# The second matrix of each expert requested by ScalarE in its own DMA queue instead of by SyncE in the common one

### What does this kernel compute?

```python
def moe_ffn(x, w_router, b_router, w1, b1, w2, b2):
    xt = x.reshape(-1, d)
    logits = (xt @ w_router + b_router).astype(F32)
    top_val, top_idx = lax.top_k(logits, TOP_K)          # TOP_K = 4
    top_w = jax.nn.softmax(top_val, axis=-1)
    comb = jnp.einsum("nk,nke->ne", top_w, jax.nn.one_hot(top_idx, N_EXPERTS, dtype=F32))
    out = jnp.zeros((xt.shape[0], d), F32)
    for e in range(N_EXPERTS):                           # 32
        hidden = xt @ w1[e] + b1[e]                      # w1[e]: 1024 x 2048
        gate = jnp.minimum(hidden[:, :D_EXPERT], SWIGLU_LIMIT)
        lin = jnp.clip(hidden[:, D_EXPERT:], -SWIGLU_LIMIT, SWIGLU_LIMIT)
        act = gate * jax.nn.sigmoid(SWIGLU_ALPHA * gate) * (lin + 1.0)
        out = out + comb[:, e:e + 1] * (act @ w2[e] + b2[e])   # w2[e]: 1024 x 1024
```

### What was edited?

The two requests of the second matrix move from SyncE's program into ScalarE's, behind the wait for the second layer that frees the buffer, and so into ScalarE's DMA queue. The condition is the same as before: the end of the second layer of expert e releases the load for expert e + 2. The second matrices of experts 0 and 1 stay with SyncE. SyncE's loop over the experts keeps the first matrix alone.

```diff
+        def load_w2(eng, e, q):
+            eng.dma_start((w2s, w2x)[e % 2][:, q, :].rearrange("p (k c) -> p k c", k=4),
+                          w2[e, 512 * q:512 * q + 512, :].rearrange("(k p) c -> p k c", p=P)).then_inc(w2_in[e % 2][q], 16)
+
...
-            load_w2(0, 0)
-            load_w2(0, 1)
+            load_w2(sp, 0, 0)
+            load_w2(sp, 0, 1)
...
-            load_w2(1, 0)
-            load_w2(1, 1)
+            load_w2(sp, 1, 0)
+            load_w2(sp, 1, 1)
             for e in range(1, NE):
                 for j in range(W1C):
                     sp.wait_ge(sm["w1_used"], 4 * (e - 1) + j + 1)
                     load_w1(e, j)
-                if e + 1 < NE:
-                    sp.wait_ge(sm["y_filled"], e)
-                    for q in range(2):
-                        load_w2(e + 1, q)
...
                 act.wait_ge(sm["y_filled"], e + 1)
+                if e + 2 < NE:
+                    for q in range(2):
+                        load_w2(act, e + 2, q)
                 for k in range(2):
                     A(ys[p % 2][64 * par:64 * par + 64, 512 * k:512 * k + 512], kd[64 * k:64 * k + 64, :], ACT.Copy).then_inc(sm["ys_ready"], 1)
```

More of the change, by code:

```diff
@@ L420, in load_w1 @@
                              w1[e, 256 * j:256 * j + 256, :].rearrange("(k p) c -> p k c", p=P)).then_inc(tile_in[s], 16)
-            def load_w2(e, q):
-                sp.dma_start((w2s, w2x)[e % 2][:, q, :].rearrange("p (k c) -> p k c", k=4),
-                             w2[e, 512 * q:512 * q + 512, :].rearrange("(k p) c -> p k c", p=P)).then_inc(w2_in[e % 2][q], 16)
             sp.wait_ge(sm["mixer_done"], 2)
```

### Where does the old version spend its time?

How to read it: one execution, slowest core, us unless ns; L and a number is a source line. 1 busy time by engine, 2 the same in 40 slices (tenths; PEclk the granted TensorE clock), 3 DMA queues, 4 the chain that set the end, 5 groups by cost and what they waited for, 6 DMA issues and landing times.

```text
span 1509.9 us, 17600 instructions
## 1 busy us (share of the span) xinstructions
PE 1357.1 (90%) x7448; PEld 706.6 (47%) x7448; DVE 407.8 (27%) x856; ACT 274.8 (18%) x483; POOL 114.3 (8%) x31
## 2 busy tenths in 40 slices
PE   5985898999989999889988899987889998999985
PEld 5975897876543333333334333334434334334321
DVE  4599788334411111011011111110101011101103
ACT  4343235530111111011101110110001101011101
POOL 2062564200000000000000000000000000000000
PEclk9997998999989999999998999997889998999998
DMA  8563222267659999999999499995819999599991
GB/s 285 104 168 98 92 86 83 67 213 264 229 215 374 415 418 419 417 415 419 417 417 413 182 395 416 418 416 210 324 59 398 417 415 394 212 395 417 417 419 61
DMA packets 112600, 452.65 MB, mean 300 GB/s; under 512 B 14376, under 2 KB 42280, under 8 KB 79176
## 3 DMA queue, kind: packets, MB, share of 16 engines
q1 hardware_dynamic: 112488, 451.16, 76.4%
HBM read 448.52 MB, written 2.62 MB: 299 GB/s over the span
## 4 chain that ended last, share of the span: by engine, by line
PE 58%; DMA 25%; DVE 10%; ACT 2%; issue 2%; POOL 1%; another core or an unknown queue 1%; SPq 0%; DVEq 0%; ACTq 0%
DMA w1s<-w_dram 24%; PE bank L1508 22%; PE bank L1520 9%; PE bank L1501 3%; PE bank L1424 3%; PE bank L1485 2%; PE bank L1230 2%; PE bank L1231 2%; PE bank L1232 2%; PE bank L1530 2%; PE bank L1432 2%; DVE w2s L932 2%; PE bank L1196 1%; PE bank L1559 1%; PE bank L1325 1%
## 5 line engine op out<-in xcount | busy, mean ns | idle before, releaser
L1508 PE MATMUL bank<-w1s,arena 128*64 128x512 f32 (+1 forms) x2560 | 491.2, 567 | 34.6 <-DMA w1s<-w_dram 34.5
L1508 PEld LDWEIGHTS bank<-w1s,arena 128*64 128x64 f32 (+1 forms) x2560 | 163.8, 137 | 360.9 <-issue 284.7
L1154 DVE TENSOR_SCALAR arena<-bank 128x256 f32<-128x256 f32 x64 | 24.2, 420 | 780.1 <-PE bank L1508 780.1
L1230 PE MATMUL bank<-hT_hi,w_hi 128*128 128x256 f32 x416 | 121.5, 292 | 5.2 <-DVE hT_lo L854 2.9
L1520 PE MATMUL bank<-gh,arena 128*64 128x512 f32 (+1 forms) x704 | 124.4, 537 | 1.7 <-ACT arena L756 1.7
L768 ACT ACTIVATE arena<-arena 128x256 f32<-128x256 f32 x64 | 23.9, 417 | 548.6 <-DVE arena L1154 548.6
L1231 PE MATMUL bank<-hT_lo,w_hi 128*128 128x256 f32 x416 | 118.7, 285 | 0.0
L1232 PE MATMUL bank<-hT_hi,w_lo 128*128 128x256 f32 x416 | 118.6, 285 | 0.0
L1520 PE MATMUL bank<-w2s,arena 128*64 128x512 f32 (+1 forms) x576 | 117.2, 572 | 0.6 <-ACT arena L756 0.6
L331 POOL TENSOR_TENSOR w_lo<-raw_w,w_hi 128x2048 fp32r<-128x2048 f32 x21 | 100.3, 4779 | 169.3 <-ACT w_hi L497 169.3
L932 DVE SCALAR_TENSOR_TENSOR w2s<-lngb,chp,w2s 128x256 f32<-128x256 f32 x120 | 87.7, 801 | 1.9 <-DVE arena L983 1.2
(11 more groups left out here) (245 smaller groups left out, 1059.8 us busy)
## 6 DMA issues: line engine op xcount, KB each, us to landing
w1s<-w_dram SPq DMA_DIRECT2D x128, 2048.0 KB, 22.5
w2s<-w_dram SPq DMA_DIRECT2D x32, 2048.0 KB, 19.9
gh<-w_dram SPq DMA_DIRECT2D x32, 2048.0 KB, 19.2
raw_w<-w_in_dram SPq DMA_DIRECT2D x24, 1024.0 KB, 5.2
w1s<-wo_dram SPq DMA_DIRECT2D x2, 2048.0 KB, 15.2
lngb<-lnp_dram SPq DMA_DIRECT2D x3, 1024.0 KB, 6.4
raw_w<-w_in_dram SPq DMA_DIRECT2D x8, 256.0 KB, 4.5
w1s<-wb_dram SPq DMA_DIRECT2D x1, 2048.0 KB, 7.9
```

Source lines behind the costliest of these rows:

```text
L1230: mm(o, lhsT=hi[:, k, j], rhs=hT_hi[:, k, :], start=k == 0, stop=False)
L1508: ins = mm(o, lhsT=tokens(2 * j + k), rhs=w1s[:, s, 2048 * k + c:2048 * k + c + cols], start=False, stop=j == W1C - 1 and k == 1, skip_gro ...
```

### What were the times without the change?

| | |
|---|---|
| median of 3 runs | 1509.98 us (1504.95 to 1513.37) |
| time of the profiled execution | 1511.84 us |
| its span | 1509.9 us |
| TensorE matmul (PE) busy | 1357.1 us, 90% |
| ScalarE (ACT) busy | 274.8 us, 18% |
| moved by DMA | 452.65 MB, mean 300 GB/s |
| chain that ended last | PE 58%, DMA 25%, DVE 10%, ACT 2% |
| `w1s<-w_dram` | 24% of the chain; 128 issues of 2048 KB by SyncE's queue, 22.5 us to landing |
| `w2s<-w_dram` and `gh<-w_dram` | 32 issues each of 2048 KB by SyncE's queue, 19.9 and 19.2 us to landing |

### Faster or slower?

Change in run time: +0.86%.

The changed kernel took 1523.44 us (median of 4 runs, 1517.5 to 1525.88) against 1507.47 us of the kernel before (median of 4 runs, 1502.05 to 1513.37). The ratio is 1.0086, with a 95% interval of 1.0051 to 1.0122: some 8 to 18 us slower. The profiled execution of the changed kernel took 1517.5 us, the fastest of its four, and that of the kernel before 1511.84 us, so a comparison of the two traces shows less than the medians do.

A forecast was written before the change was run, and what follows sets the result against it. DMA limits three stretches at 416 to 417 GB/s, TensorE the rest. Delays of 5 to 7.5 us at 801 and 1018 and 4 to 6.3 at 1258 sum to 14 to 21 us: forecast 1525 us, range 1510 to 1537.

The forecast's parts named there:

- The mechanism: In their own queue, second-matrix tiles share the DMA engines with first-matrix tiles, so each expert's last tile lands 5 to 7.5 us later.
- full stretches: Three stretches ending at wide experts near 801, 1018 and 1258 us: DMA full at 416 to 417 GB/s, 30.2 us per expert.
- The split: DMA sharing from 779.58 to 794.59 us: equal gives second-matrix tiles 7.5 us of transfer, by descriptor size 5 us.
- served in order: Rival at the DMA engines: queues served nearly in request order, not slower, 1504 to 1510 us; same 0.21, faster 0.07.
- the last one: Stretch up to 1480 us: pays nothing, since no later matrix stands in its way.
- the place in line: Second-matrix tiles no longer behind first-matrix tiles: 5 to 7.5 us at 801 and at 1018, 4 to 6.3 at 1258.
- a delay inside a full stretch is given back: Inside a DMA-full stretch the 30.2 us period stays; the delay is paid once, where the stretch ends.
- ScalarE's issues: Two issues on ScalarE (0.92 to 1.89 us on SyncE) delay copies with some 14 us of slack: no cost.

### Why was the prediction right, and what its sum left out?

**Direction and size.** The prediction was 1525 us with a range of 1510 to 1537; 1523.44 us was measured, with a ratio of 1.0086 (1.0051 to 1.0122). Some 15 us were forecast, and 16.0 us lie between the medians. The mechanism was right; that the sum came so close is in part luck. In the one pair of traces 14.7 us are lost at the ends of the three full stretches, but 4.6 of them are matmuls at a lower clock, which was not in the sum. The changed kernel also comes to the experts 4.2 us earlier, and 5.0 us come back in the wide experts, so at the last expert these two traces differ by 5.7 us. The executions traced were 5.9 us faster than the median of the changed kernel and 4.4 us slower than that of the kernel before, and no trace shows where a median execution spends the rest.

**The main cause.** In its own queue the second matrix no longer stands behind the first-matrix tiles that TensorE is waiting for, but takes a part of the DMA rate from them. With only three of the 30 second matrices moved to ScalarE's queue, those of the experts 13, 19 and 25, which run wide passes and so end the full stretches, the kernel took 1528.49 us, ratio 1.0143 (1.0093 to 1.0193). With the other 24 moved and only six left to SyncE, those three and the ones of experts 14, 20 and 26, it took 1511.01 us, ratio 1.0021 (0.9998 to 1.0044). The kernels before took 1509.04 and 1509.41 us beside these two. So the loss hangs on which transfers compete and not on how many are issued by ScalarE.

**The split.** The prediction left open whether the split is equal in bytes (7.5 us lost over 15 us) or by descriptor size, 4 KB against 8 KB (5 us), or not there at all, if requests were served in order. The changed kernel's DMA queues between 780 and 795 us (packets, MB, share):

```profile
DMA packets 1065, 6.23 MB, mean 416 GB/s; under 512 B 48, under 2 KB 48, under 8 KB 562
...
q1 hardware_dynamic: 534, 4.11, 65.8%
q10 hardware_dynamic: 530, 2.11, 35.2%
```

Both queues get the same number of packets, 534 and 530, and so the one with 8 KB rows gets two thirds of the bytes. It is the split by descriptor size. The Trainium skill says in "DMA: Bandwidth & Descriptors", section "Queues, rings and completion order", that each DMA engine goes round between the queues that have work, a packet at a time. This trace agrees in the equal counts; how many descriptors make one turn no run here shows. The same page says under "Issuing engines are not separate DMA queues" that requests of several engines end on the same 16 DMA engines and interleave; the unchanged 416 to 418 GB/s agree.

**Where it is paid.** The prediction put 5 to 7.5 us at the ends of the first two full stretches, 4 to 6.3 us at the third, and nothing at the last one. Followed at the vector engine's first step behind each first layer, the changed kernel lost 4.9, 3.2, 6.6 and 0.2 us there: 14.7 us for the three, against a sum of 14 to 21. But 1.7 us of the first and 2.9 us of the third are matmuls at a lower clock (below), which the sum did not hold. What is left for the place in line is 3.2, 3.2 and 3.7 us, together 10.1, so this term was set too high at every one of the three ends. With three second matrices alone moved it came out at 5.7 us each, within the forecast for one end. There the second queue is empty ahead of each request, and the last tile's request grows from 26.41 to 32.12 us. With all 30 moved both queues share the DMA engines through the whole stretch, and it takes 26.69 us; no run tells how much of the difference this makes. The claim that a delay inside a full stretch is given back is borne out: in the last stretch the changed kernel was 10.9 us behind at expert 29 and 5.7 at expert 31, as at its start (5.5).

**What was missed.** Two terms were not in the sum. First, the clock. In the kernel before TensorE's waits for the first matrix come in 25 pieces of up to 2.4 us from 560 us on. In the changed kernel most early tiles arrive in time and the wait gathers in front of the last. These are the last tiles of the three full stretches, and then the first of them in the kernel before:

```profile
793.61 5.35 PE L1507 MATMUL bank<-w1s,arena 128*64 128x512 f32 x16 [3.31 <-DMA w1s<-w_dram]
...
1002.22 3.65 PE L1507 MATMUL bank<-w1s,arena 128*64 128x512 f32 x16 [1.47 <-DMA w1s<-w_dram]
...
1246.03 6.52 PE L1507 MATMUL bank<-w1s,arena 128*64 128x512 f32 x16 [3.28 <-DMA w1s<-w_dram]
...
794.59 3.65 PE L1508 MATMUL bank<-w1s,arena 128*64 128x512 f32 x16 [1.36 <-DMA w1s<-w_dram]
```

Where the wait was 3.3 us the 16 matmuls took 5.35 and 6.52 us, and where it was 1.4 or 1.5 us they took 3.65 us. The granted clock over them was 0.68 and 0.55 in the slow cases and 1.00 in the kernel before; with levels of 1.2 and 2.4 GHz it fell to the lower one for a part of the time. Inside a full stretch this costs little, as DMA sets the pace there and delays are given back; behind the last tile it is paid, with 1.7 us at the end of the first stretch and 2.9 us at the end of the third. Second, the wide expert's own last tile competes with the second matrix asked for just before it. In the changed kernel this is hidden behind the first delay; with only the matrices of 13, 19 and 25 put back to SyncE it showed as waits of 1.72 and 0.88 us, and that kernel still took 1520.09 us, ratio 1.0075 (1.0048 to 1.0103). That is 11 us above the kernel before, where some 20 us is the estimate for the changed kernel's experts (16.0 us between the medians, and the 4.2 us by which it comes to them earlier). This kernel has no such head start (it comes to expert 2 at the same time as the kernel before, to 0.1 us).

**ScalarE's issues.** The prediction gave them no cost. Where the changed kernel has them, behind the wait for the second layer, that holds: they delay the copy behind them by about 1 us (issue at 778.33, copy at 779.31), and with 24 pairs of them left the kernel is at 1.0021. It is a matter of place: with the two issues in front of the first sigmoid, TensorE waited 26.8 us in 28 waits for what comes behind it, against 1.4 us in two waits before. The prediction took two issues as 0.92 to 1.89 us on SyncE; there they took up to 2.33 us, and in the changed kernel 0.93 to 1.63 us on ScalarE, which changes nothing in the sum.

**What stays open.** Why the mixer ran 4.2 us shorter in the changed kernel is not known. Two more kernels without second matrices in SyncE's loop showed it, and the kernel before and three with some of them there did not; 15 vector steps took 14.4 to 14.6 us in the one group and 23.1 in the other. In the one pair of traces the wide experts gave 5.0 us back, 3.1 of them at expert 20. Their matmuls ran at the lower clock for different parts of the passes in each trace (64 matmuls of a second layer took 3.66 us in one and 5.35 in another), and no run tells how much of that is the change. Also, the kernel with six matrices put back was 9 us faster in the median than the one with three, while the waits that the trace shows removed are 2.6 us. Another 1.5 us is a second layer at a lower clock in expert 13 (5.17 against 3.66 us), which need not come from the matrices; the rest was not traced to a row.

### What carries over to other kernels?

Here a second DMA queue added no bandwidth where the engines were full; it changed who went first. Before a prefetch that is needed late is moved into a queue of its own, ask what then stands beside it, and look at the last tile that the compute waits for and not at the median time to landing. One common queue in the order of need worked as a priority here, at no cost. And a full stretch gave delays back until it ended, so look for the price at its last expert and the one behind it. When a sum fits the total, check its terms one by one in the trace: here they fitted less well than the total did.

### What did the runs show of the hardware?

- With two queues full, the packets were shared evenly (534 to 530), so 8 KB rows took 65.8% and 4 KB rows 35.2% of the DMA engines' time, and moved 4.11 and 2.11 MB. So in this kernel the row length of a transfer set its weight against the other queue.
- Two issues of 2 MiB each held ScalarE for 0.94 us in most experts of the changed kernel, and up to 1.63 us.
- Waits of 3.31 and 3.28 us in front of the last tile were followed by 16 matmuls of 5.35 and 6.52 us, partly at the lower clock. Waits of 1.3 us each, with matmuls between them, were not (3.65 us for 16). To gather small waits into one cost clock here, though the total hardly changed (33.2 us in 25 waits before, 34.6 us in 16 after, from 560 us on).
